# Two mixers' input projections, slots two to six: three products of rounded halves instead of plain fp32, with the low half made by an accumulating DMA

### What does this kernel compute?

```python
def hybrid_mixer(x, w_in, dw_w, dw_b, cln_g, cln_b, sc_w, a_log, dt_bias, on_g, w_out):
    h = x @ w_in                                   # the projections
    c_val, c_gate, q, k, v, z, b_logit, a_logit = jnp.split(h, IN_SPLITS_2, axis=-1)
    y_conv = conformer_conv(c_val, c_gate, dw_w, dw_b, cln_g, cln_b)   # 31 taps
    y_dn = gated_deltanet(q, k, v, z, b_logit, a_logit, sc_w, a_log, dt_bias, on_g)
    return jnp.concatenate([y_conv, y_dn], axis=-1) @ w_out

def second_block(x, ...):
    for layer in range(DEPTH):
        m = hybrid_mixer(x, ...)
        x = layer_norm(DEEPNORM_ALPHA * x + m, ...)
        f = swiglu(x, ...) if layer % 2 == 0 else moe_swiglu(x, ...)
        x = layer_norm(DEEPNORM_ALPHA * x + f, ...)
    return x
```

### What was edited?

Slots two to six of each mixer are computed in three products of fp32r halves (high weight x high activation, high x low, low x high): 48 matmuls instead of 16 in plain fp32. ScalarE makes the high half of the activations in two pieces and VectorE their low half. For each of the five slots ScalarE copies the weights from the ring to a high half, then copies that, negated, into the slot's place in `ring_lo`; GpSimd then starts a DMA that reads the same weights from HBM again and adds them to the negated high half in SBUF, which leaves the low half. TensorE waits for that DMA. The buffers lie over SBUF that is not in use at that time.

```diff
+        mix_hi = {2: at_t, 3: at_k, 4: at_b, 5: at_z, 6: at_o}
+        LOW_DMA = (2, 3, 4, 5, 6)
+        def low_count(n, layer):
+            same = [m for m in LOW_DMA if m % 3 == n % 3]
+            return 16 * (layer * len(same) + same.index(n) + 1)
+        def mix_low_halves(pool, tag, layer):
+            for n in LOW_DMA:
+                pool.wait_ge(act_done, AC.at(tag + f"minus{n}"))
+                pool.dma_start(ring_lo[:, n % NSLOT, :], stream[stream_slot("mix" + tag, n)], accum_op=ALU.add)\
+                    .then_inc(low_landed[n % 3], 16)
...
@@ mix_tensor, project(n)
                 if n >= 2:
                     pe.wait_ge(act_done, AC.at(tag + f"ev{n - 2}"))
+                if n in mix_hi:
+                    if n == min(mix_hi):
+                        pe.wait_ge(vec_done, VE.at(tag + "x.lo"))
+                    if n in LOW_DMA:
+                        pe.wait_ge(low_landed[n % 3], low_count(n, layer))
...
+                    for h in range(2):
+                        cols = slice(h * P, (h + 1) * P)
+                        for k in range(KD):
+                            for i, (w_, x_) in enumerate(((hi, mx_hi), (hi, mx_lo), (lo_, mx_hi))):
+                                mm = pe.matmul(PS[6 + n % 2][:, h * T:(h + 1) * T], w_[:, k, cols], x_[:, k, :],
+                                               start=(k == 0 and i == 0), stop=(k == KD - 1 and i == 2))
+                    mm.then_inc(slots_used, 1)
+                    return
@@ mix_scalar
+            rga.start("mix" + tag, 0)
+            freed_after = {6: 2}
+            def high(n):
+                rga.k = n
+                src = rga.take(act)
+                if n in freed_after:
+                    act.wait_ge(slots_used, used(freed_after[n] + 1))
+                act.activation(mix_hi[n][:, :], src, ACT.Copy).then_inc(act_done, AC.step(tag + f"high{n}"))
+                if n in LOW_DMA:
+                    a_wait(act)
+                    act.activation(ring_lo[:, n % NSLOT, :], mix_hi[n][:, :].bitcast(F32), ACT.Copy, scale=-1.0)\
+                       .then_inc(act_done, AC.step(tag + f"minus{n}"))
+            for half in range(2):
+                part = slice(4 * half, 4 * half + 4)
+                if not last:
+                    act.wait_ge(act_done, AC.at(f"next.xT{1 + 4 * half}", L1[1]))
+                    act.wait_ge(vec_done, VE.at(f"next.xT{3 + 4 * half}", L1[1]))
+                act.activation(mx_hi[:, part, :], xT[:, part, :], ACT.Copy).then_inc(act_done, AC.step(tag + f"x.hi{half}"))
             if last:
                 act.wait_ge(vec_done, VE.at(tag + "wide"))
             act.dma_start(par[:, wide:NP2], par2_d[layer][:, wide:NP2]).then_inc(wide_loaded, 16)
...
+            high(2)
+            high(3)
             for y in (sel_both[0:36, :], row_both[0:36, :, :].rearrange("p j t -> p (j t)")):
...
             evac(0)
+            high(4)
             act.wait_ge(vec_done, VE.at(tag + "z"))
             act.activation(rows[1], rows[1], ACT.Sigmoid).then_inc(act_done, AC.step())
             evac(1)
...
             evac(2)
+            high(5)
             act.wait_ge(vec_done, VE.at(tag + "gc"))
...
             evac(3)
+            high(6)
             for n in range(4, 8):
                 evac(n)
@@ mix_vector
+            for half in range(2):
+                part = slice(4 * half, 4 * half + 4)
+                v.wait_ge(act_done, AC.at(tag + f"x.hi{half}"))
+                v.tensor_tensor(mx_lo[:, part, :], xT[:, part, :], mx_hi[:, part, :].bitcast(F32), ALU.subtract)\
+                 .then_inc(vec_done, VE.step(tag + "x.lo" if half else None))
             if last:
                 v_wide(v, p2("lnfg"), p2("lnfb"), tag + "wide")
@@ gpsimd
+                if tag in ("mixA", "mixB"):
+                    Steps.segment_now = tag
+                    mix_low_halves(pool, tag[3:], int(tag == "mixB"))
                 for_segment(("pool", pool, None, None), tag, loops, body(tag))
```

More of the change, by code:

```diff
@@ L211, in build @@
             out_hi1 = over("out_hi1", [P, SLOT])
+        with ExitStack() as shared:
+            over("pad8", [P, 5272])
+            at_z, at_k = over("at_z", [P, SLOT]), over("at_k", [P, SLOT])
+            over("pad9", [P, 1032])
+            mx_hi, mx_lo = over("mx_hi", [P, KD, T]), over("mx_lo", [P, KD, T])
+            at_b = over("at_b", [P, SLOT])
+            over("pad10", [P, 16896 + NT * 512 - 14496 - SLOT])
+            at_t = over("at_t", [P, SLOT])
+        with ExitStack() as shared:
+            over("pad11", [P, 16896 + 2 * NT * 512])
+            at_o = over("at_o", [P, SLOT])
         big = sb("big", [P, 16896])
@@ L234, in build @@
         slots_split = sem("slots_split")
+        low_landed = [sem(f"low_landed{i}") for i in range(3)]
         pe_done = sem("pe_done")
@@ L1810, in project @@
                     pe.wait_ge(act_done, AC.at(tag + f"ev{n - 2}"))
+                if n in mix_hi:
[3 more added lines that the diff above has]
+                        pe.wait_ge(low_landed[n % 3], low_count(n, layer))
+                    else:
+                        pe.wait_ge(vec_done, VE.at(tag + f"low{n}"))
+                    hi, lo_ = (y.rearrange("p (k n) -> p k n", n=UNIT) for y in (mix_hi[n][:, :], ring_lo[:, n % NSLOT, :]))
+                    for h in range(2):
[6 more added lines that the diff above has]
+                    return
                 project_half(n, w, 0)
```

### What did one profiled run look like?

How to read it: one execution, slowest core, us unless ns; L and a number is a source line. 1 busy time by engine, 2 the same in 40 slices (tenths; PEclk the granted TensorE clock), 3 DMA queues, 4 the chain that set the end, 5 groups by cost and what they waited for, 6 DMA issues and landing times.

```text
span 2466.0 us, 39543 instructions
## 1 busy us (share of the span) xinstructions
PE 2377.6 (96%) x16122; PEld 2111.1 (86%) x16122; DVE 1848.9 (75%) x2171; ACT 1420.5 (58%) x1584; POOL 0.2 (0%) x4
## 2 busy tenths in 40 slices
PE   7999999999999999999999998999999999999997
PEld 7999889899998998886998885788898888888786
DVE  7765755577667443976544975989999999989888
ACT  4665543447455343433342433778888888777665
POOL 0000000000000000000000000000000000000000
PEclk9999999999999999999999998999999999999998
DMA  6434455344345454314544304999999999999897
GB/s 256 149 126 160 173 209 192 150 145 154 134 158 206 182 192 157 137 53 171 205 154 157 137 19 158 351 354 408 421 420 419 420 418 416 388 346 367 337 347 280
DMA packets 105300, 593.40 MB, mean 241 GB/s; under 512 B 17440, under 2 KB 17824, under 8 KB 48800
## 3 DMA queue, kind: packets, MB, share of 16 engines
q1 hardware_dynamic: 95888, 585.40, 61.7%
q10 hardware_dynamic: 9232, 5.47, 0.8%
HBM read 589.79 MB, written 1.05 MB: 240 GB/s over the span
## 4 chain that ended last, share of the span: by engine, by line
PE 76%; DVE 15%; issue 5%; ACT 3%; DMA 1%; DVEq 0%; ACTq 0%; POOLq 0%; PEldq 0%; SPq 0%
PE bank L628 22%; PE bank L2635 21%; PE bank L913 12%; PE bank L1803 7%; DVE wlo L718 7%; DVE ring_lo L887 2%; PE bank L1199 2%; ACT whi L712 2%; PE bank L1214 1%; PE bank L2022 1%; PE bank L2576 1%; PE bank L1835 1%; DMA ring<-in_stream 1%; PE bank L2066 1%; PE bank L2666 1%
## 5 line engine op out<-in xcount | busy, mean ns | idle before, releaser
L718 DVE TENSOR_TENSOR wlo<-ring,whi 128x2048 fp32r<-128x2048 f32 x428 | 973.0, 2288 | 103.0 <-ACT whi L712 100.4
L712 ACT ACTIVATE whi<-ring 128x2048 fp32r<-128x2048 f32 x431 | 819.1, 1910 | 87.8 <-PE bank L2635 55.7
L2635 PE MATMUL bank<-whi,xhi 128*128 128x256 f32 (+1 forms) x1344 | 408.7, 330 | 5.0 <-POOLq L3125 2.0
L2635 PE MATMUL bank<-wlo,xhi 128*128 128x256 f32 (+1 forms) x1344 | 394.9, 319 | 0.0
L2635 PEld LDWEIGHTS bank<-whi,xhi 128*128 128x128 f32 x1344 | 256.0, 190 | 36.0 <-DVE wlo L718 16.6
L2635 PEld LDWEIGHTS bank<-wlo,xhi 128*128 128x128 f32 x1344 | 256.7, 191 | 17.2
L887 DVE TENSOR_TENSOR ring_lo<-ring,slot_hi 128x1024 fp32r<-128x1024 f32 x160 | 192.1, 1221 | 100.8 <-ACT slot_hi L864 93.5
L628 PE MATMUL bank<-xhi,whi 128*128 128x256 f32 x864 | 245.2, 284 | 2.5 <-DVE xlo L590 1.3
L628 PE MATMUL bank<-xhi,wlo 128*128 128x256 f32 x864 | 245.2, 284 | 0.0
L628 PE MATMUL bank<-xlo,whi 128*128 128x256 f32 x864 | 245.2, 284 | 0.0
L864 ACT ACTIVATE slot_hi<-ring 128x1024 fp32r<-128x1024 f32 x160 | 166.0, 1053 | 105.4 <-PE bank L913 75.7
(11 more groups left out here) (539 smaller groups left out, 4392.0 us busy)
## 6 DMA issues: line engine op xcount, KB each, us to landing
ring<-in_stream SPq DMA_DIRECT2D x555, 1024.0 KB, 7.4
par<-in_par ACTq DMA_DIRECT2D x2, 2048.0 KB, 9.9
con<-in_con SPq DMA_DIRECT2D x1, 1216.0 KB, 10.7
X<-in_x SPq DMA_DIRECT2D x2, 512.0 KB, 3.9
out_y<-X SPq DMA_DIRECT2D x2, 512.0 KB, 2.6
par<-in_par ACTq DMA_DIRECT2D x2, 448.0 KB, 6.1
par<-in_par ACTq DMA_DIRECT2D x2, 157.5 KB, 4.3
con<-in_con SPq DMA_DIRECT2D x1, 64.0 KB, 5.3
```

Source lines behind the costliest of these rows:

```text
L712: act.activation(whi[:, place_of(tag, k), :], src, ACT.Copy).then_inc(act_done, AC.step(tag + f".w{k}"))
L718: v.tensor_tensor(wlo[:, at, :], src, whi[:, at, :].bitcast(F32), ALU.subtract).then_inc(slots_split, 1)
L2635: mm = pe.matmul(out, left, right, start=start and i == 0, stop=stop and i == len(pairs) - 1)
```

### How fast was the old version?

| | |
|---|---|
| median of 3 runs | 2466.98 us (2466.26 to 2468.37) |
| the profiled execution | 2468.13 us, span in the trace 2466.0 us |
| TensorE matmul busy (PE) | 2377.6 us, 96% of the span |
| VectorE (DVE) / ScalarE (ACT) busy | 1848.9 us, 75% / 1420.5 us, 58% |
| GpSimd (POOL) busy | 0.2 us |
| moved by DMA | 593.40 MB, mean 241 GB/s |
| chain that ended last | TensorE 76%, VectorE 15%, issue 5%, ScalarE 3%, DMA 1% |
| the projections (L1803) in that chain | 7% |

### Did it help?

About level: a run takes 0.49% more time than it did.

The changed kernel is slower: 2481.74 us median (2470.67 to 2484.69, 7 runs) against 2466.98 us, ratio 1.0049 with a 95% interval of 1.0036 to 1.0063. A second set of 10 runs, beside other runs of the kernel before (2467.22 us), gave 2476.93 us and 1.0035 [1.0014, 1.0056]. The profiled execution took 2470.67 us, the shortest of the seven, so its trace shows less of the loss than the medians do. The 17 executions of both sets lie in two groups, seven from 2468.1 to 2474.2 us and ten from 2479.5 to 2485.7, with none between, so a median here moves with how many of each a set holds.

The account below looks back on a forecast made before the run. TensorE has no gap in the projections, but its 12 us saved turn into waits for the low half; a nearly full VectorE's late start remains, 2 to 3 us a layer, 5 to 6 in all: 2472.5 us, range 2462 to 2488.

Parts of the forecast that it names:

- The saved columns (12 us): Both mixers' projections: 48 rounded-half matmuls take 5.76 us against 6.97 us a plain slot; five slots, two layers could give 12 us.
- The late start of the taps (4 us): ScalarE's passes before the second eviction move its sigmoid from 987.24 to about 991; VectorE's convolution taps start behind it.
- That this late start remains as the loss, 2 to 3 us a layer: Saved columns turn into waits for the low half; VectorE's late start remains, 2 to 3 us a layer, 5 to 6 in all.
- the right sign: Whole program: slower, given a chance of 0.46, against 0.17 for faster by over 0.2% and 0.37 for within 0.2%.
- VectorE can't catch up: Behind the late taps VectorE is nearly full, 19.42 of 20 us, later 25.04 of 26, so can't recover much of 4 us.
- The landing (7.4 us as a floor): Each slot adds 1 MB of traffic; a plain load lands in 7.4 us, taken as the floor for an accumulating transfer.
- Slot six, to start no earlier than before: Its negated half comes at about 1010, its transfer lands at 1017.5 or later, so TensorE starts slot six no earlier.

### Why was the prediction right about the direction and wrong about the size?

The prediction was 2472.5 us, 5.5 us slower, between 2462 and 2488; measured were 2481.74 us, 14.8 us slower, and 2476.93 us, 9.7 us slower, in two sets of runs.

**The main cause.** The shorter products did save their columns, about 12 us in both mixers, but waits for the accumulating transfers and a lower clock took more than that back. In two profiled executions of the changed kernel TensorE waited 10.4 and 13.6 us for the low halves. By the trace's clock records it stood at the lower of its two levels (1.2 instead of 2.4 GHz) for 19.9 and 30.1 us of the mixers, against 6.7 us before (granted clock over the two mixers 0.99 and 0.95, and 0.97 and 0.94, against 0.99 and 0.99); half of the difference, 6.6 and 11.7 us, is an estimate of what that cost. In the second mixer it also waited 2.2 and 1.5 us for ScalarE. Less the 12 us saved that makes 7.2 and 14.8 us, and the mixers took 6.2 and 13.4 us more. No term for VectorE is left over: TensorE's waits for it were 2.9 us a mixer before and after. Taking the transfers out brought the ratio from 1.0049 and 1.0035 to 1.0015, so by the medians they carry more than half of the loss.

**Why there is no gain even without them.** Here VectorE comes in. With the transfers taken away, TensorE was 7.5 us ahead behind slot seven and 2.0 us ahead at the end of the first mixer, VectorE was busy 32.71 of the 33 us between, and TensorE's waits for it rose to 7.7 us. So VectorE limits what the saved columns can bring, but it isn't what made the changed kernel slower.

**The saved columns (12 us): right.** Slots of 48 products followed each other at about 5.8 us where nothing disturbed them, against 5.76 forecast, and plain ones at 6.9, against 6.97. TensorE's busy time over the program fell by 11.9 us in one execution, and by only 2.1 in the other, where more of it ran at the lower clock.

**The late start of the taps (4 us): right for the first mixer, too small for the second.** It was 3.1 us in the first. In the second it was 6.3 us, because VectorE's split of the activations went ahead of its wide products there, and those hold back ScalarE's parameters and passes. The prediction read one mixer and doubled it.

**That this late start remains as the loss, 2 to 3 us a layer: the step that failed.** In the profiled execution that took 2470.67 us, TensorE needed 105.0 us from behind slot seven to the end of each mixer, as in the kernel before, and waited no longer for VectorE; in the other, 2481.34 us, it needed 106.7 us there, with the clock lower and the same waits for VectorE. The loss forecast for VectorE came from the transfers and the clock, so the right sign owes something to luck. The two layers weren't alike either: the first mixer went from 168.5 to 168.1 and 172.3 us, the second from 168.4 to 175.0 and 178.0. TensorE's clock, which the prediction left out, is the missing term: granted clocks of 0.83 to 0.95 stand in the windows, and slots that take 5.9 us undisturbed took 7.2 to 8.6.

**"VectorE can't catch up": only with fewer columns.** With ScalarE's passes alone, and TensorE in plain fp32, the taps began 2.7 us late in the first mixer and it took 168.5 us as before; the second took 174.9 instead of 168.4 us, of which 1.6 were longer waits for VectorE. With the products shortened and the transfers gone, an order that starts the taps on time gave the first mixer 0.3 us, with the second group of taps still 2.4 us late, and the second mixer 3.8 us, which stand in the granted clock (0.99 instead of 0.96). So how much of the limit is VectorE's work, and how much ScalarE's passes ahead of its taps, isn't parted.

**The landing (7.4 us as a floor): the term that was mis-sized.** As a floor it held, but accumulating transfers landed after 9.7 to 14.8 us, median 11.9. The 7.4 us was the median of all plain loads in the program; in the first mixer's projections they landed after 4.9 us, and after 10.4 beside the transfers. The Trainium skill, "DMA: Bandwidth & Descriptors", section "SWDGE vs HWDGE vs iDMA", says that an accumulating DMA can only be issued from GpSimd; the ten here were, and their 10.49 MB are on the software queue, but no run here tried another engine. The Trainium skill, "Collectives: The Full Stack", section "The bandwidth ceiling: the fold count and why AG ≠ RS ≠ AR", says of the adding step of a collective that it reads two sources and so about halves the rate; here too an added MB held the engines 1.9 times as long as a plain one (0.20% against 0.105% of the span per MB), whether for the same reason isn't shown.

**Slot six, to start no earlier than before: right, but not the only one to wait.** In the first mixer its transfer was issued 39.2 us after the first projection, landed 11.06 us later, and TensorE began the slot 50.4 us after the first projection, against 49.6 before. But TensorE also waited for slot two and others, six waits in either execution, the longest of them (4.7 and 4.2 us) for slot two of the second mixer. Moving the 16 low products behind the 32 others, in a version whose result lacks part of the products, went with waits of 5.4 us and a ratio of 1.0015.

**What stays open.** One execution's unchanged part varied by 12.5 us between the profiles (2120.1 to 2132.6 us), so the small ratios of the runs without transfers, with other order, or with passes alone can't be parted from each other. Why the clock falls behind one wait and not behind another of the same length isn't shown, and neither is what sets the two groups of execution times (2468.1 to 2474.2 and 2479.5 to 2485.7 us). The landings differ by place: in two profiles the second and third transfer of a mixer, the second begun 3.7 us after the first, took 13.0 to 14.8 us and the others 9.5 to 12.4; with the transfers at least 6.7 us apart, in the other order of ScalarE's passes, all took 9.5 to 12.5. That speaks for transfers that hold each other up, and no run was made to test it.

### What carries over to other kernels?

Where one engine is busy for the whole of a stretch and a second for nearly all of it (here 33 and 31.74 of 33 us), a cut in the first is worth little more than the second's idle time (here 2.0 of 7.5 us were left): add that up over the stretch before counting saved columns. Work moved to a third engine is priced by what stands behind it in that engine's order, and in every layer that orders it otherwise. A DMA in place of a vector instruction puts its landing time into the chain; give it independent work to hide behind, such as the products that don't need it. Take its price from loads in the same stretch, not from the program's median, and count what it does to the other loads there.

### What did the runs show of the hardware?

An accumulating DMA of 1 MB from HBM into SBUF landed after 11.9 us in the median, beside plain loads and other such transfers. Plain loads of the same size landed after 4.9 us in the same stretch of the kernel before, and after 10.4 us beside the accumulating ones. Per MB an accumulating transfer took 1.9 times the share of the DMA engines; in stretches of 20 us with them the share stood at 1.01 to 1.02 at only 246 to 261 GB/s, where plain loads alone reached 420 GB/s in this program. The changed kernel's time also scattered more: 2468.1 to 2485.7 us in ten runs, against 2461.3 to 2472.3 us in the 31 runs of the kernel before beside them. TensorE's clock was at its lower level for 19.9 and 30.1 us of the mixers in two executions of the changed kernel, against 6.7 us before; waits of 2.55 and 3.63 us had slots of 7.4 and 7.2 us behind them, and one of 2.94 us a slot of 5.89 us.
